# Transposing the cached keys of the sample sequences: TensorE and ScalarE, or a bf16 copy in DRAM and transposing DMAs

## The diff under test

The kernel gets a DRAM scratch `ckb` of 16 x 256 x 1024 in bf16. During the scan GpSimd issues 16 DMAs, each casting one `ck[s]` from float32 in DRAM to bf16 in `ckb`, between weight loads and the small powers of its list. After the v stage's work SyncE issues 16 transposing DMAs, each from `ckb[s]` to one of two `kTs` buffers, and each from the third on behind the scores of sample s-2. The 256 transposes of TensorE, the 32 copies of ScalarE, the 16 loads of GpSimd and the `Kb` buffers go; the score matmuls stay where they were and wait for the DMA.

```diff
@@ -112,6 +112,7 @@
     o_mk = dout("o_mk", [256, 1024]); o_mv = dout("o_mv", [256, 1024])
     o_ssm_s = dout("o_ssm_s", [16, 8, 128, 128]); o_conv_s = dout("o_conv_s", [48, 1536])
     o_gv = dout("o_gv", [64, 1024])
+    ckb = nc.dram_tensor("ckb", [16, 256, 1024], BF16).ap()
 
 
     hn = nc.alloc_sbuf_tensor("hn", [128, 8 * TT], BF16)
@@ -143,6 +144,7 @@
     mgS = alloc(8 * 64, BF16).rearrange("p (c t) -> p c t", c=8)
     Ts = alloc(64, BF16); toks = alloc(64)
     diagD = alloc(8 * 128, BF16).rearrange("p (c t) -> p c t", c=8)
+    top[0] = (top[0] + 31) // 32 * 32
     common = top[0]
 
     memnT = alloc(8 * 256, BF16).rearrange("p (k m) -> p k m", k=8)
@@ -226,9 +228,10 @@
     ua = alloc(2 * TT, BF16).rearrange("p (c t) -> p c t", c=2)
     sg = [alloc(512, BF16) for i in range(3)]
     tmp = [alloc(512) for i in range(2)]
-    Kb = [view(k_at + i * 4096, 2048, BF16).rearrange("p (m e) -> p m e", m=2) for i in range(2)]
-    kTs = alloc(2048, BF16).rearrange("p (c m) -> p c m", c=8)
+    kTs = [alloc(2048, BF16).rearrange("p (c m) -> p c m", c=8)]
     S_all = alloc(512).rearrange("p (m s) -> p m s", m=2)
+    kTs += [alloc(2048, BF16).rearrange("p (c m) -> p c m", c=8)]
+    assert top[0] <= k_at
 
     top[0] = common
     pTs = alloc(512, BF16).rearrange("p (m s) -> p m s", m=2)
@@ -383,7 +386,8 @@
         """)
 
     POOL_SCAN = pieces("""
-        w.11 w.12 w.13 w.14 w.15 w.16 w.17 w.18 w.19 pow.0.0 moved w.20 pow.0.1 w.21 pow.0.2 w.22 w.23 pow.0.3 w.24 w.25 w.26 pow.1.0 pow.1.1 pow.1.2 pow.1.3
+        w.11 c.0 w.12 c.1 w.13 c.2 w.14 c.3 w.15 c.4 w.16 c.5 w.17 c.6 w.18 c.7 w.19 c.8 pow.0.0 moved w.20 c.9 pow.0.1 w.21 c.10 pow.0.2 w.22 c.11 w.23
+        c.12 pow.0.3 w.24 c.13 w.25 c.14 w.26 c.15 pow.1.0 pow.1.1 pow.1.2 pow.1.3
         """)
 
     V_EARLY = 8
@@ -478,6 +482,12 @@
             e.dma_start(out=dst, in_=src).then_inc(*H.mark("gm"))
         sp.wait_ge(*D.at("v", 16, "gv"))
         e.dma_start(out=o_gv, in_=vg[V_TILES.index(16) % 5][0:64, :]).then_inc(*O.mark("gv"))
+        sp.wait_ge(*D.at("v", 13, "bf"))
+        for s in range(16):
+            sp.wait_ge(*W.at("keys", s))
+            if s >= 2:
+                sp.wait_ge(*P.at("sk", s - 2, "s"))
+            e.dma_start_transpose(out=kTs[s % 2], in_=ckb[s]).then_inc(*H.mark("kT%d" % (s % 2), s))
 
 
         def residual_rows(i):
@@ -599,6 +609,8 @@
         for name, *at in POOL_SCAN:
             if name == "w":
                 load(*BLOCKS[at[0]])
+            elif name == "c":
+                e.dma_start(out=ckb[at[0]], in_=ck[at[0]]).then_inc(*W.mark("keys", at[0]))
             elif name == "pow":
                 power(*at)
             elif name == "moved":
@@ -611,18 +623,8 @@
                 e.tensor_copy(mix[:, 2048:4096], mix[:, 20 * TT + 2048:20 * TT + 4096]).then_inc(*G.mark("mem", "moved"))
         load(*BLOCKS[27])
 
-        def load_keys(s):
-            if s < 2:
-                po.wait_ge(*P.at("gsetup", "bias", 1))
-            else:
-                po.wait_ge(*P.at("sk", s - 2, "kT", 1))
-            e.dma_start(out=Kb[s % 2], in_=ck[s].rearrange("(m p) e -> p m e", p=128)).then_inc(*W.mark("K%d" % (s % 2), s))
-
         for k, i in enumerate(V_TILES):
             root("v", i, 32 + 4 * (k % 4))
-            if k == 11:
-                load_keys(0)
-                load_keys(1)
 
         def load_out(j):
 
@@ -639,8 +641,6 @@
 
         load(*BLOCKS[28])
         for s in range(16):
-            if s >= 2:
-                load_keys(s)
             if s in (2, 3):
                 load(*BLOCKS[27 + s])
             if s == 3:
@@ -1058,25 +1058,15 @@
                     ins = e.matmul(bank(b)[:, i * 128:(i + 1) * 128], mixT[:, j, t0:t0 + 128], WT[:, j, :], start=True, stop=True)
                 ins.then_inc(*P.mark("gmlp", j, q))
 
-        def sample_keys(s):
-            pe.wait_ge(*W.at("K%d" % (s % 2), s))
-            for hb in range(2):
-                b = take(SEVEN, ("kTs", s, hb), (A, ("sk", s, "kT", hb)))
-                for c in range(4):
-                    for mt in range(2):
-                        ins = e.transpose(bank_bf(b)[:, c * 256 + mt * 128:c * 256 + (mt + 1) * 128], Kb[s % 2][:, mt, (4 * hb + c) * 128:(4 * hb + c + 1) * 128], ident_b[:, :])
-                ins.then_inc(*P.mark("sk", s, "kT", hb))
-
         def sample_scores(s):
             b = take(SEVEN, ("ss", s), (D, ("sk", s, "s")))
-            for hb in range(2):
-                pe.wait_ge(*A.at("sk", s, "kT", hb))
+            pe.wait_ge(*H.at("kT%d" % (s % 2), s))
             for c in range(8):
                 pe.wait_ge(*A.at("proj", "q", c, 4))
             for mt in range(2):
                 for h in range(4):
                     for cc in range(2):
-                        ins = e.matmul(bank(b)[:, mt * 16 + h * 4:mt * 16 + h * 4 + 4], kTs[:, 2 * h + cc, mt * 128:(mt + 1) * 128],
+                        ins = e.matmul(bank(b)[:, mt * 16 + h * 4:mt * 16 + h * 4 + 4], kTs[s % 2][:, 2 * h + cc, mt * 128:(mt + 1) * 128],
                                        mixT[:, 16 + 2 * h + cc, SMP + 4 * s:SMP + 4 * s + 4], start=cc == 0, stop=cc == 1)
             ins.then_inc(*P.mark("sk", s, "s"))
 
@@ -1084,15 +1074,11 @@
             for cc in range(2):
                 for q in range(5):
                     project("u", 2 * n + cc, q, SEVEN)
-                    if q == 1:
-                        sample_keys(4 * n + cc)
                     if q == 3:
                         sample_scores(4 * n + cc)
             for cc in range(2):
                 for q in range(5):
                     project("gate", 2 * n + cc, q, SEVEN)
-                    if q == 1:
-                        sample_keys(4 * n + 2 + cc)
                     if q == 3:
                         sample_scores(4 * n + 2 + cc)
                     if q > 0:
@@ -1101,8 +1087,6 @@
         for q in range(5):
             project("u", 6, q, SEVEN)
             project("u", 7, q, SEVEN)
-            if q < 4:
-                sample_keys(12 + q)
             project("gate", 6, q, SEVEN)
             project("gate", 7, q, SEVEN)
             if q < 4:
@@ -2087,29 +2071,16 @@
         for k in range(V_EARLY, 34):
             v_half(k)
 
-        def sample_keys(s):
-            for hb in range(2):
-                ac.wait_ge(*P.at("sk", s, "kT", hb))
-                ac.wait_ge(*P.at("sk", s - 1, "s"))
-                ac.wait_ge(*D.at("v", 13, "bf"))
-                e.copy(kTs[:, 4 * hb:4 * hb + 4, :], bank_bf(ps.of("kTs", s, hb)).rearrange("p (c m) -> p c m", c=4)).then_inc(*A.mark("sk", s, "kT", hb))
-
         for n in range(3):
             for cc in range(2):
                 for q in range(5):
                     evacuate("u", 2 * n + cc, q)
-                    if q == 1:
-                        sample_keys(4 * n + cc)
             for cc in range(2):
                 for q in range(5):
                     evacuate("gate", 2 * n + cc, q)
-                    if q == 1:
-                        sample_keys(4 * n + 2 + cc)
         for q in range(5):
             evacuate("u", 6, q)
             evacuate("u", 7, q)
-            if q < 4:
-                sample_keys(12 + q)
             evacuate("gate", 6, q)
             evacuate("gate", 7, q)
```

## The computation

```python
def memory_branch(q, gate, mem_k, mem_v):           # mem_k: cache_mem_k[0] for the samples
    qh = q.reshape(bsz, t, MEM_HEADS, MEM_HEAD_DIM).astype(jnp.float32)
    s = jnp.einsum('bthd,bmhd->bhtm', qh, mem_k.astype(jnp.float32)) * (MEM_HEAD_DIM ** -0.5)
    p = jax.nn.softmax(s, axis=-1)
    o = jnp.einsum('bhtm,bmhd->bthd', p.astype(mem_v.dtype), mem_v).reshape(bsz, t, MEM_WIDTH)
```

## Baseline

| | |
|---|---|
| median of 3 runs | 971.83 us (968.74 to 1073.57) |
| profiled execution, span | 970.6 us (cores 960.0 to 970.6 us) |
| busy TensorE (PE) / VectorE / ScalarE / GpSimd | 91% / 60% / 53% / 17% |
| 640 to 660 us: PE, ScalarE busy | 20.00 and 10.86 of 20 us, granted clock 1.00, DMA engines 0.42 busy |
| 600 to 620 us: PE, DMA engines | 20.00 us, 1.17 (transfers overlap) |
| 250 to 350 us: PE, DMA engines | 97.08 of 100 us, 0.19 |
| 720 to 760 us: PE | 31.75 of 40 us |

### Its profile

One profiled execution on the slowest core, in us unless ns is written; L12 is line 12 of the kernel. 1 busy time (PEld: TensorE's weight loads), 2 busy tenths in 40 slices (PEclk: granted clock), 3 DMA queues, 4 the chain that ended last, 5 costly groups with the idle time before them and its releaser, 6 DMA issues.

```text
span 970.6 us, 19288 instructions; the slowest of 8 cores (960.0 to 970.6 us)
## 1 busy us (share of the span) xinstructions
PE 885.5 (91%) x6856; PEld 481.6 (50%) x6856; DVE 578.4 (60%) x984; ACT 514.0 (53%) x882; POOL 161.9 (17%) x192
## 2 busy tenths in 40 slices
PE   2788998998999999999998899999988999998986
PEld 1334544556656555555554345555543555444433
DVE  3679995716766658989867772462452633333332
ACT  3566877456777567877772125555761322322210
POOL 2300001011002100000002232100330234233300
PEclk9989999899999999999999899999998999999999
DMA  9962104529302403030102039854899389999841
GB/s 213 207 85 88 55 2 44 74 30 181 48 2 33 67 2 45 1 45 2 23 23 45 22 55 128 118 82 67 119 167 216 98 199 238 220 214 234 209 141 54
DMA packets 101576, 94.54 MB, mean 97 GB/s; under 512 B 6114, under 2 KB 83714, under 8 KB 101484
## 3 DMA queue, kind: packets, MB, share of 16 engines
q0 software_dynamic: 54832, 43.10, 34.2%
q1 hardware_dynamic: 46652, 50.22, 17.2%
HBM read 116.16 MB, written 20.24 MB: 141 GB/s over the span
## 4 chain that ended last, share of the span: by engine, by line
PE 64%; DMA 16%; DVE 8%; issue 5%; ACT 4%; SPq 1%; POOL 0%; DVEq 0%; ACTq 0%; POOLq 0%
PE pp L747 22%; PE pp L911 11%; PE pp L1159 8%; DMA o_ssm_s<-ar 6%; PE pp L975 4%; DMA ring<-w_in 3%; DMA o_ssm_s<-mix 3%; DMA ar<-c_utri_s 2%; DMA o_mk<-mix 2%; PE pp L877 2%; PE pp L1067 1%; DVE ar L1301 1%; PE pp L923 1%; PE pp L939 1%; PE pp L853 1%
## 5 line engine op out<-in xcount | busy, mean ns | idle before, releaser
L747 PE MATMUL pp<-hn,ring 128*128 128x512 bf16 (+1 forms) x1120 | 230.2, 358 | 9.8 <-ACT hn L1846 4.2
L747 PEld LDWEIGHTS pp<-hn,ring 128*128 128x128 bf16 x1120 | 97.0, 99 | 113.7 <-issue 17.4
L911 PE MATMUL pp<-hn,ring 128*128 128x512 bf16 (+1 forms) x640 | 124.6, 342 | 4.3 <-DVE mix L1546 1.8
L1357 DVE SCALAR_TENSOR_TENSOR mix<-pp,ar,mix 128x509 f32<-128x509 f32 (+1 forms) x144 | 97.4, 738 | 19.6 <-ACT mix L1856 19.1
L1159 PE MATMUL pp<-hn,mix 128*128 128x512 bf16 (+1 forms) x420 | 96.2, 381 | 0.0
L1713 DVE TENSOR_TENSOR ar<-pp,ar 128x512 f32<-128x512 f32 (+1 forms) x34 | 23.2, 690 | 115.8 <-PE pp L1159 105.6
L577 POOL TENSOR_TENSOR ar<-ar 128x1 f32<-128x1 f32 (+1 forms) x53 | 37.5, 708 | 308.8 <-DVE ar L1720 137.1
L911 PEld LDWEIGHTS pp<-hn,ring 128*128 128x128 bf16 x640 | 53.3, 98 | 60.5 <-issue 8.5
L1159 PE MATMUL pp<-ring,mix 128*128 128x512 bf16 (+1 forms) x300 | 74.7, 399 | 3.6 <-DVE mix L1822 3.6
L1159 PEld LDWEIGHTS pp<-hn,mix 128*128 128x128 bf16 (+1 forms) x420 | 41.8, 99 | 50.3 <-issue 1.9
L975 PE MATMUL pp<-ring,hn 128*128 128x512 bf16 (+1 forms) x272 | 61.5, 383 | 0.0
(11 more groups left out here) (301 smaller groups left out, 1605.1 us busy)
## 6 DMA issues: line engine op xcount, KB each, us to landing
ring<-w_in POOLq DMA_DIRECT2D x27, 512.0 KB, 11.0
ar<-x_p SPq DMA_DIRECT2D x20, 512.0 KB, 8.5
ar<-ck POOLq DMA_DIRECT2D x16, 512.0 KB, 7.0
ar<-cv POOLq DMA_DIRECT2D x16, 512.0 KB, 9.2
y_p<-ar SPq DMA_DIRECT2D x16, 512.0 KB, 5.6
mix<-x_p SPq DMA_DIRECT2D x12, 512.0 KB, 7.3
ar<-st_ssm SPq DMA_DIRECT2D x22, 256.0 KB, 8.2
o_ssm_s<-ar SPq DMA_DIRECT2D x22, 256.0 KB, 8.3
```

What stands on the lines that cost most here:

```text
L747: ins = e.matmul(bank(b)[:, 0:n], w[:, k, (c % 2) * 128:(c % 2) * 128 + 128], hnT[:, k, lo:lo + n], start=k == 0, stop=k == 7)
L911: ins = e.matmul(bank(b)[:, 0:n], w[:, k, (c % 2) * 128:(c % 2) * 128 + 128], hnT[:, k, lo:lo + n], start=k == 0, stop=k == 7)
L1357: e.scalar_tensor_tensor(to, row[:, 0:509 + kk] if q == 0 else row[:, kk:kk + 509], cwc[:, c, 1 + kk:2 + kk], to, ALU.mult, ALU.add).then_ ...
```

## Expected

TensorE was taken to bound the kernel between about 578 and 720 us. From 971.8 us, 16.9 us of transposes came off, 1 us of waits and 3 us for casts were added: 959 us, range 946 to 985 us.

## On the chip

Run time went up by 2.3%.

The changed kernel takes 994.14 us (988.69 to 997.21) against 972.96 us for the kernel before: a ratio of 1.0228, 95% interval 1.0199 to 1.0256. It is about 22 us slower, where 959 us had been forecast. Times here are medians of all executions; ratios and intervals leave out those in which one die ran at a lower granted clock and took some per cent longer, as the one of 1073.57 us of the kernel before and one of 1091.83 us in the last experiment.

The account below looks back on a forecast made before the run.

Parts of the forecast that it names:

- about 4 us of all DMA engines per cast: Scan: 43.10 MB on the software queue took 332 us of 16 engines, so about 4 us for each 512 KB transfer.
- I charge 3 us: Scan, about 217 to 236 us: some 24 us more DMA work stretches stores and delays weights, adding 3 us.
- both ways in which they would hurt: Scan: the first six or so casts stretch two stores of 7.8 us and delay the weights behind them; 3 us together.
- most of the scan has DMA to spare: Scan: the 16 added casts mostly find spare DMA, except the first six or so at about 217 to 236 us.
- 16.9 us of TensorE: About 578 to 720 us: all 256 transposes stand in TensorE's own program, so removing them takes 16.9 us off the end.
- ScalarE's 28.9 us of copies: About 578 to 720 us: ScalarE is busy about half the stretch, so removing its 28.9 us of copies alone gives nothing.
- allowance of 1 us for late keys: u and gate stage: transposing DMAs mostly fit the time they have, with 1 us allowed for waits.
- 5 to 12 us for a transposing DMA: u and gate stage: estimated time of each transposing DMA, against 7.0 us from issue to landing of a plain load.
- some 17 us: u and gate stage: time for each transposing DMA, starting after scores two samples back, at about 9 us of TensorE per sample.
- way to slower: From about 571 us, 16 serial transposing DMAs of 12 us need 192 us; scores end near 763 us, kernel about 1015 us.

Follow-up runs that it names:

- the last experiment: Kernel with the casts moved, its 14 loads of output weights issued only after the scores of sample 15: 981.04 us in one execution, against 971.21 us before.

## Looking back

### Why the prediction was wrong

**The main cause: casts ahead of weights in one queue.** The change put 16 casts of 512 KB between the weight loads of the scan. Added alone to the kernel before, with the keys still turned by TensorE, they made it take 993.26 us against 970.8 us, 22.5 us more and as much as the whole change (994.14 us). With the same casts moved to where GpSimd waits for a slot anyway, the scan was almost as short as before (v projection from 493.0 to 498.9 us; before 490.9 to 497.5 us) and the kernel took 972.39 us. TensorE was busy without a gap from 250 to 270 us there, though the casts kept the DMA engines about as full (shares of 0.99 and 1.08 in the two halves, 1.08 and 1.07 in the changed kernel, 0.03 and 0.01 before). So nearly all of the loss is the casts' place, not their traffic.

**The size of the traffic was right, its price was not.** The prediction took about 4 us of all DMA engines per cast, from the software queue's busy time, and this holds: seven casts keep the engines full until 280 us instead of 250 us, 30/7 = 4.3 us each. The failed step is "I charge 3 us", the term for what the casts do to the scan, which measured 22.5 us. The prediction named both ways in which they would hurt, stretched stores and delayed weights, but did not compare the delay with the slack of the weights. On the slowest core the first weights of q stood behind four casts, 4 x 4.3 = 17 us. Before, they landed at 242.8 us and were first used at 247.4 us, a slack of 4.6 us; on two other cores TensorE already waited 0.2 and 0.4 us for them. With the casts they landed 38.06 us after their issue at 226.66 us, and their first matmuls started 17.5 us later than before. TensorE was idle for 7.7 us just before, and its granted clock was 0.50 from 260 to 270 us, where it had been 1.00: the same stretch of its program took 6.5 us in place of 4.0 us. These 17.5 and 2.5 us are the 20.0 us that TensorE is late by at 327 us. A second pair of casts ahead of a later load of q weights, for which it waits 4.3 us, belongs to the rest of the 26.7 us lost in the scan. Counting DMA time against the average of a stretch ("most of the scan has DMA to spare") says nothing of a burst.

The stores were stretched as well: one store of `o_mk` landed after 14.1 us in place of 7.8 us, ScalarE waited 9.9 us for it and TensorE 8.0 us for ScalarE. That wait was over at 233.8 us, and every core waited for the weights of q after it. So it did not set the time on top of them; what it would cost alone was not tried.

The Trainium skill's page "DMA: Bandwidth & Descriptors", section "Two DMAs through the same engine are not ordered", states that within one queue of one DMA engine descriptors start in order. The trace agrees: the seven loads and seven casts of the burst landed in the order of their issue, about 4.5 us apart.

**The gain was sized right, and then lost.** The prediction valued the 256 transposes at 16.9 us of TensorE. With plain loads in place of the transposing DMAs, so that almost nothing waits, the u and gate stage took 129.7 to 131.6 us against 145.9 to 147.7 us before, and the kernel 952.74 us against 970.8 us, 18.1 us less. That confirms the term, and that ScalarE's 28.9 us of copies added nothing to speak of.

**The allowance of 1 us for late keys was wrong.** The prediction estimated 5 to 12 us for a transposing DMA from the 7.0 us of a casting load and set it against some 17 us. The typical one keeps to that (median 7.1 us in the changed kernel on its slowest core), but the worst took 25.9 us, and TensorE waited 13.0 us in all on that core. In the kernel with the casts moved, the waits reached 17.5 us on a core, and turning in the DMA cost 972.39 - 952.74 = 19.7 us over plain loads of the same bytes, all of the gain. Part of this is the clock: on one core 16.7 us of waits brought the mean granted clock of the stage from 1.00 to 0.96 and made it 21.7 us longer. The waits come beside bursts of weight loads: between 660 and 690 us no core had any, and with the 14 rows of output weights held back, the waits beside them, up to 8.7 us, were gone on every core of the one execution measured (981.04 us, as TensorE then waited for those rows). The prediction's way to slower, DMAs of 12 us each one after another through the whole stage, was not what happened either.

The Trainium skill's page "Advanced Engine Details and Errata", section "X-Bar Transpose (TRN2)", states that transposing DMAs on trn2 are as fast as regular DMAs. Here the measurement differs: on one core the transposing ones landed after 4.5, 7.8 and 22.1 us (least, median, most), plain ones of the same 512 KB at the same place after 3.3, 4.2 and 10.6 us.

**Put together**, from 970.8 us: transposes off TensorE, with keys loaded plainly and casts in the gaps, -18.1 us (952.74 us); turning in the DMA, +19.7 us (972.39 us); casts in their place in the scan, +21.8 us (994.14 us). The prediction had -16.9, +1 and +3. It needed both misses to be this far off: 971.8 - 16.9 with one of the two terms as measured and the other as predicted is about 978 us. What makes the waits larger on some cores than on others (1.0 to 13.0 us among the eight of the changed kernel) is open, and so is why a transposing DMA suffers from a burst more than a plain one.

### What to carry to other kernels

A DMA moved to a stage with idle engines is not free if it is issued ahead of a load that is just in time: look at the burst, count the engine time that stands ahead of each load in its queue, and compare it with that load's slack. Put bulk work behind the last urgent load before a gap. A transposing DMA should be priced by its landing time beside the heaviest traffic of the stage, not by the median of a plain load, and with two buffers one late transfer can stall the consumer. A stall of TensorE costs its length and the slower clock after it.

### What the runs showed of the hardware

- Seven loads and seven casts, all of 512 KB on the queue that GpSimd issues, issued from 215.3 to 245.7 us, landed in the order of issue from 224.4 to 283.5 us.
- A transposing DMA holds its issuer longer: 1648 to 9937 ns on SyncE's queue for 512 KB, against 359 to 943 ns for a plain one. The 16 transposing DMAs raise that queue's packets from 51004 to 79932, and its share of 16 engines from 20.5% of 953.1 us (195 us) to 24.7% of 972.5 us (240 us): 45/16 = 2.8 us of all engines more for each.
- Beside casting weight loads a transposing DMA lands late and the core's DMA engines get less done: a share of 1.54 at 81 GB/s in one window, where with plain loads they showed 0.77 at 138 GB/s.
- A cast from DRAM to DRAM takes the engines about as long as a casting load into SBUF of the same size: the software queue's packets took 332 us of 16 engines with 16 loads of keys and 340 us with 16 casts instead, 0.5 us more for each.
- After an idle stretch of 7.7 us TensorE's granted clock was 0.50 from 260 to 270 us, its lower level of 1.2 GHz, and four matmuls of 128x512 took 1.86 us in place of 1.03 us.
